# A routing chain reordered, an embedding product moved into it, a job table moved behind it, and another order of splitting at the end

### What is the reference?

```python
def moe_swiglu(v, w_router, wg, wu, wd):          # second layer: top 2 of 8 experts
    logits = (v @ w_router).astype(jnp.float32)
    probs = jax.nn.softmax(logits, axis=-1)
    top_w, top_i = lax.top_k(probs, TOP_K)
    top_w = top_w / jnp.sum(top_w, axis=-1, keepdims=True)
    gates = jnp.sum(jax.nn.one_hot(top_i, N_EXPERTS, dtype=jnp.float32) * top_w[..., None], axis=-2)
    y = jnp.zeros(v.shape, jnp.float32)
    for e in range(N_EXPERTS):
        y = y + gates[..., e:e + 1] * swiglu(v, wg[e], wu[e], wd[e]).astype(jnp.float32)
    return y.astype(v.dtype)
...
        v = rmsnorm(h, norm_ffn[i])
        h = h + ffn                                # dense in layer 0, moe_swiglu in layer 1
        gate = jax.nn.sigmoid(rmsnorm(h, norm_ple[i]) @ w_ple_gate[i])
        h = h + (p[i] @ w_ple_proj[i]) * gate      # the embedding product is p[i] @ w_ple_proj[i]
    return rmsnorm(h, norm_final)
```

### Which lines change?

In the routing chain VectorE no longer makes the low part of a weight unit ahead of the logits, ScalarE loads its table of exponentials earlier, the low half of the normalised tokens is made in four pieces around the selection, and the gates are worked out after the first job's 0/1 matrix. The second layer's embedding product is made there too, in four parts (`embed`), and kept in `hn`. The table of the further jobs is worked out on VectorE in four places of the first job, and the number of jobs is read after that job. At the end y's first half is split and scattered for both token tiles before its second, h is turned in two steps, and the split of the next weight unit lies after that on VectorE.

```diff
-            order += [("logitsT", "v"), ("logits", "v"), ("rank", "v")]
-            order += [(("pp", 1, n), "v") for n in range(3)]
+            order += [("logitsT", "v"), ("logits", "v"), (("pp", 1, 0), "a"), (("pp", 1, 1), "a"), ("rank", "v")]
+            order += [(("pp", 1, 2), "a"), (("pp", 1, 3), "a")]
             order += [(("normT", 5, b), "v") for b in range(4)]
...
+                embed(0)
+                embed(1)
...
                 mm(bank[:, 16:24], ones, m[:, 8:16], start=False, stop=True).then_inc(filled, 1)
+                embed(2)
+
+            def embed(n):
+
+                tokens(psum[PP_BANK[n]], rows(split(U0[("pp", 1)])), (PH[:, 1, :, :], PL[:, 1, :, :]), 2,
+                       slice(n * FG, (n + 1) * FG)).then_inc(filled, 1)
...
-                pe.wait_ge(ys_ready, nj)
-                scatter(0, (2, 3))
-                scatter(1, (0, 1))
-
-            def ple(L, base, further, jobs=0):
+                for half in range(2):
+                    if half:
+                        pe.wait_ge(ys_ready, nj)
+                    else:
+                        pe.wait_ge(y_low_half, 1)
+                    for t in range(NT):
+                        place = PICKT[:, t * P:(t + 1) * P]
+                        bank, at = psum[(2, 0)[t] + half][:, :], slice(half * 512, (half + 1) * 512)
+                        mm(bank, place, YH[:, at], start=True, stop=False)
+                        mm(bank, place, YL[:, at], start=False, stop=True).then_inc(scat_full, 1)
+
+            def ple(L, gates, further, jobs=0):
                 if L:
                     last_job_end(jobs)
-                    pe.wait_ge(e_silu, 4 * jobs)
-                w = rows(split(base, further))
-                for n in range(4):
-                    if L and n == 2:
-                        last_scatter(jobs)
-                    if L and n == 3:
-                        pe.wait_ge(scat_done, 4 * jobs + 4)
-                        for b in range(4):
-                            turn_h(b, b)
-                    tokens(psum[4 + n], w, (PH[:, L, :, :], PL[:, L, :, :]), 2,
-                           slice(n * FG, (n + 1) * FG)).then_inc(filled, 1)
-                    if not L and n < 2:
-                        pe.wait_ge(h_piece, H_PIECE["down", n])
-                        for b in (2 * n, 2 * n + 1):
-                            turn_h(b, LEFT[b])
+                    last_scatter(jobs)
+                    for c in range(2):
+                        pe.wait_ge(scat_done, 4 * jobs + 2 * c + 2)
+                        for b in (2 * c, 2 * c + 1):
+                            turn_h(b, 4 + b)
...
+                    embed(3)
+                    job(0, first=True)
                     pe.wait_ge(table_ready, 1)
                     nj = NE + nc.tensor.value_load(JT[0:1, 15:16], min_val=0, max_val=NJMAX - NE)
...
-                act.wait_ge(used_up, PER_JOB * nj - 1)
-                high(UE + 1, PER_JOB // RING * nj)
                 act.wait_ge(used_up, PER_JOB * nj)
                 y_high(0)
                 y_high(1)
-                high(UE + 2, PER_JOB // RING * nj)
+                high(UE + 1, PER_JOB // RING * nj)
...
+                    fn(WARM[:, 1:2], WARM[:, 0:1], ACT.Exp)
                     act.wait_ge(rstd_ready, 5)
-                    for t in range(NT):
+
+                    def normalised_high(t):
                         fn(NH[:, t, :], h[:, t, :], ACT.Copy, scale=STAT[:, 2, 4, t:t + 1]).then_inc(nh_ready, 1)
+
+                    def embedded(n):
+                        bank = take(("pp", 1, n), PP_BANK[n])
+                        fn(hn[:, :, n * FG:(n + 1) * FG], bank[:, :].rearrange("p (a n) -> p a n", a=2),
+                           ACT.Copy).then_inc(emptied["a"], 1)
+
+                    normalised_high(0)
                     act.wait_ge(rt_shift, 1)
                     for t in range(NT):
                         fn(RT[:, 2, t * 8:(t + 1) * 8], RT[:, 1, t * 8:(t + 1) * 8], ACT.Exp,
                            accum_out=RT[:, 3, t:t + 1]).then_inc(rt_exp, 1)
+                    normalised_high(1)
+                    follow(("out", L, 3))
+                    for n in range(3):
+                        embedded(n)
                     gather_high(0)
+                    embedded(3)
+                    follow(("pp", L))
+                    job(0, first=True)
...
-                low(U0[("out", L, 3)] + SPLIT_RING)
+                if L == 0:
+                    low(U0[("out", L, 3)] + SPLIT_RING)
...
+                def normalised_low(t, half):
+
+                    at = slice(half * 512, (half + 1) * 512)
+                    dve.wait_ge(nh_ready, t + 1)
+                    stt(NL[:, t, at], h[:, t, at], STAT[:, 2, 4, t:t + 1], NH[:, t, at].bitcast(F32),
+                        ALU.mult, ALU.subtract).then_inc(hn_ready, 1)
+
+                normalised_low(0, 0)
...
+                normalised_low(0, 1)
+                normalised_low(1, 0)
+                normalised_low(1, 1)
...
-                    nc.vector.tensor_copy(JC[:, 0:NE, t], place[:, 8 * t:8 * t + 8])
-                    last = nc.vector.tensor_copy(JC[:, 0:NE, 2 + t], gates[:, 8 * t:8 * t + 8])
+                    last = nc.vector.tensor_copy(JC[:, 0:NE, 2 + t], RT[:, 13, 8 * t:8 * t + 8])
                 link(last)
 
-            def further_jobs():
...
+                else:
+                    overfull()
...
+                y_low(0, 2 * nj - 1).then_inc(y_low_half, 1)
+                y_low(1, 2 * nj).then_inc(ys_ready, 1)
+                for half in range(2):
+                    for t in range(NT):
+                        add_to_h(t, half, (2, 0)[t] + half, 4 * nj + 2 * half + t - 3)
                 low(UE + 1, PER_JOB * nj)
-                y_low(0, 2 * nj - 1)
-                y_low(1, 2 * nj).then_inc(ys_ready, 1)
-                for t in range(NT):
-                    for half in range(2):
-                        add_to_h(t, half, (2, 0)[t] + half, 4 * nj + 2 * t + half - 3)
...
+                    if L:
+                        tt(HS[:, n % 2, :].rearrange("p (a n) -> p a n", a=2), hn[:, :, n * FG:(n + 1) * FG],
+                           SG[:, n % 2, :].rearrange("p (a n) -> p a n", a=2), ALU.mult).then_inc(gated_step, 1)
+                        dve.wait_ge(gated_step, n + 1)
...
-                    further_jobs()
+                    route_gates()
+                    low(U0[("out", L, 3)] + SPLIT_RING)
                     gather_low(0)
+                    low(U0[("pp", L)] + SPLIT_RING)
+                    job(0, first=True)
...
```

More of the change, by code:

```diff
@@ L151, in taking_order @@
     order = product_order()
[L152 to L162, removed]
+    pp = [x for x in order if x[0][:2] == ("pp", 0)]
+    turned = [x for x in order if x[0][:2] == ("normT", 3)]
+    order = [x for x in order if x not in pp + turned]
+    at = order.index((("pg", 0, 0), "a"))
+    order[at:at] = pp[0:2] + turned[0:1] + pp[2:3] + turned[1:2] + pp[3:4] + turned[2:4]
     return order
@@ L342, in trunk_kernel @@
         ys_ready = sem("exp_y_split")
+        y_low_half = sem("last_y_first_half_split")
+        gated_step = sem("last_gate_applied")
         scat_full = sem("scatter_full")
@@ L360, in trunk_kernel @@
                 UNITS += [("dd", ND - 1), ("pp", L)] + [("pg", L, n) for n in range(4)]
+            else:
+                UNITS += [("pp", L)]
         U0 = {u: n for n, u in enumerate(UNITS)}
         UE = len(UNITS)
-        TAIL = [("pp", 1)] + [("pg", 1, n) for n in range(4)]
+        TAIL = [("pg", 1, n) for n in range(4)]
+        PP_BANK = (6, 7, 0, 1)
         NSMALL = 9
@@ L872, in ple @@
+            def ple(L, gates, further, jobs=0):
                 if L:
                     last_job_end(jobs)
-                    pe.wait_ge(e_silu, 4 * jobs)
-                w = rows(split(base, further))
-                for n in range(4):
-                    if L and n == 2:
-                        last_scatter(jobs)
-                    if L and n == 3:
-                        pe.wait_ge(scat_done, 4 * jobs + 4)
-                        for b in range(4):
-                            turn_h(b, b)
-                    tokens(psum[4 + n], w, (PH[:, L, :, :], PL[:, L, :, :]), 2,
-                           slice(n * FG, (n + 1) * FG)).then_inc(filled, 1)
-                    if not L and n < 2:
-                        pe.wait_ge(h_piece, H_PIECE["down", n])
-                        for b in (2 * n, 2 * n + 1):
-                            turn_h(b, LEFT[b])
+                    last_scatter(jobs)
[3 more added lines that the diff above has]
+                            turn_h(b, 4 + b)
+                else:
+                    w = rows(split(U0[("pp", 0)]))
+                    for n in range(4):
+                        tokens(psum[4 + n], w, (PH[:, 0, :, :], PL[:, 0, :, :]), 2,
+                               slice(n * FG, (n + 1) * FG)).then_inc(filled, 1)
+                        if n < 2:
```

(111 more changed lines are left out.)

5 lines of the change are left out of this document (2 added, 3 removed).

### What did one profiled run look like?

The page is one execution under the profiler, slowest core; times in us unless marked ns, Lnnn a source line. Parts: engine busy times, 40 slices in busy tenths (PEclk is TensorE's granted clock), DMA queues, the critical chain, the costliest instruction groups (busy, mean ns, idle before and its releaser), DMA issues.

```text
span 1750.6 us, 24703 instructions
## 1 busy us (share of the span) xinstructions
PE 1657.1 (95%) x9365; PEld 1462.1 (84%) x9365; DVE 1375.9 (79%) x1310; ACT 1083.6 (62%) x1104; POOL 126.5 (7%) x160
## 2 busy tenths in 40 slices
PE   7979799999999787899999999999999999999987
PEld 6978699999999677788888888888888888888877
DVE  5587865555647977788898898998998988988975
ACT  5553544343745435577777777777777777777765
POOL 0027400000000860000000000000000000000000
PEclk9995899999999689799999999999999999999999
DMA  9530056656465004499999999999999999999970
GB/s 322 170 121 1 1 168 195 191 190 190 135 183 167 1 1 145 174 383 336 380 355 345 374 362 342 375 357 343 369 367 344 359 358 360 358 338 370 365 280 25
DMA packets 180915, 446.43 MB, mean 255 GB/s; under 512 B 8044, under 2 KB 82424, under 8 KB 180856
## 3 DMA queue, kind: packets, MB, share of 16 engines
q1 hardware_dynamic: 180856, 445.61, 71.6%
HBM read 444.54 MB, written 1.05 MB: 255 GB/s over the span
## 4 chain that ended last, share of the span: by engine, by line
PE 62%; DVE 3%; issue 1%; ACT 1%; DVEq 0%; ACTq 0%
PE bank L542 18%; PE bank L544 18%; PE bank L543 18%; PE bank L767 2%; PE bank L777 1%; PE bank L652 1%; PE bank L639 1%; ACT W L941 1%; DVE X L1547 0%; DVE X L1427 0%; DVE X L1440 0%; PE bank L796 0%; PE bank L797 0%; DVE W L1343 0%; DVE X L1450 0%
## 5 line engine op out<-in xcount | busy, mean ns | idle before, releaser
L1343 DVE TENSOR_TENSOR W<-ring,W 128x2048 fp32r<-128x2048 f32 x421 | 963.3, 2290 | 259.3 <-ACT W L941 257.6
L941 ACT ACTIVATE W<-ring 128x2048 fp32r<-128x2048 f32 x421 | 806.4, 1917 | 347.2 <-PE bank L544 346.8
L542 PE MATMUL bank<-W,VH 128*128 128x512 f32 x896 | 352.2, 393 | 0.5 <-DVE W L1343 0.5
L544 PE MATMUL bank<-W,VL 128*128 128x512 f32 x896 | 349.5, 390 | 0.0
L543 PE MATMUL bank<-W,VH 128*128 128x512 f32 x896 | 349.2, 390 | 0.0
L542 PE MATMUL bank<-W,HH 128*128 128x512 f32 x536 | 211.1, 394 | 4.6 <-DVE HL L1739 4.6
L544 PE MATMUL bank<-W,HL 128*128 128x512 f32 x536 | 209.5, 391 | 0.0
L543 PE MATMUL bank<-W,HH 128*128 128x512 f32 x536 | 209.5, 391 | 0.0
L544 PEld LDWEIGHTS bank<-W,VL 128*128 128x128 f32 x896 | 168.5, 188 | 35.4
L542 PEld LDWEIGHTS bank<-W,VH 128*128 128x128 f32 x896 | 168.7, 188 | 35.1 <-issue 0.9
L543 PEld LDWEIGHTS bank<-W,VH 128*128 128x128 f32 x896 | 168.6, 188 | 33.9
(11 more groups left out here) (251 smaller groups left out, 2301.2 us busy)
## 6 DMA issues: line engine op xcount, KB each, us to landing
ring<-in_w_exp_gate_dram SPq DMA_DIRECT2D x112, 1024.0 KB, 5.6
ring<-in_w_exp_up_dram SPq DMA_DIRECT2D x112, 1024.0 KB, 5.4
ring<-in_w_exp_down_dram SPq DMA_DIRECT2D x112, 1024.0 KB, 5.3
ring<-in_w_in_dram SPq DMA_DIRECT2D x34, 1024.0 KB, 5.7
ring<-in_w_dense_gate_dram SPq DMA_DIRECT2D x11, 1024.0 KB, 5.4
ring<-in_w_dense_up_dram SPq DMA_DIRECT2D x11, 1024.0 KB, 5.3
ring<-in_w_dense_down_dram SPq DMA_DIRECT2D x11, 1024.0 KB, 5.0
ring<-in_w_out_dram SPq DMA_DIRECT2D x8, 1024.0 KB, 6.0
```

The costliest lines, as they stand in the source:

```text
L542: mm(out, left[0], right[0], start=start, stop=False, skip_group_check=True)
L544: return mm(out, left[1], right[0], start=False, stop=stop, skip_group_check=True)
L941: fn(W[:, n % SPLIT_RING, 0, :], ring[:, n % RING, :], ACT.Copy).then_inc(high_ready, 1)
L1343: tt(W[:, s, 1, :], ring[:, n % RING, :], W[:, s, 0, :].bitcast(F32), ALU.subtract).then_inc(split_ready, 1)
```

### How fast was the old version?

| | |
|---|---|
| median of three runs | 1752.06 us (1746.76 to 1752.73) |
| profiled execution, its span | 1752.28 us, 1750.6 us |
| busy PE / DVE / ACT | 95% / 79% / 62% of the span |
| mean granted TensorE clock | 0.955 of full speed |
| last product of the router, in the trace | starts at 695.25 us |
| first gather product, first expert product | 708.49 us, 715.55 us |
| end of the last expert product, start of the last sigmoid | about 1707.6 us, 1740.75 us |

### What did the forecast say?

The jobs keep TensorE full, so the change acts on the two stretches where it waits. Routing 8.3 + end 1.5 - further jobs' table 0.8 = 9 us won, giving 1743 us, range 1738 to 1749.

### Faster or slower?

Run time stayed within half a per cent, down by 0.47%.

| | before | after |
|---|---|---|
| median, 10 runs each | 1751.07 us (1746.65 to 1753.62) | 1743.7 us (1740.0 to 1744.94) |
| ratio after to before | | 0.9953, 95% interval 0.9942 to 0.9964 |
| profiled execution, its span | 1752.28 us, 1750.6 us | 1743.69 us, 1741.9 us |
| mean granted TensorE clock | 0.955 | 0.961 |

The account below looks back on a forecast made before the run.

Parts of the forecast that it names:

- The routing: Routing stretch: 5 + 3.5 + 1.2 - 1.4, about 8.3 us won.
- a case given 0.47: Whole kernel: the changed time lies within 0.5% of the time before; chance 0.47.
- The chain ahead of the gather: Routing: weight unit's low part and most of the tokens' low half leave the chain; gather starts about 5 us sooner, near 703.5.
- The clock stays at 2.4 GHz: Routing: embedding's products fill much idle time, so the clock probably holds; 3.5 us on the gather, 1.2 us on first expert products.
- The strongest way to the other side: Routing: thin rank products let the clock fall before the gather; only some 4 us won, 1748 us; within 0.5% had chance 0.47.
- The last embedding part ahead of the first job: Routing: the last part of twelve products stands ahead of the first job and costs 1.4 us.
- The table of exponentials loaded early: Routing: with the weight unit's low part off the chain and this early load, the selection ends about 3.5 us sooner.
- The table of the further jobs: First job: about 5 us of VectorE work lands where VectorE has little slack; 0.8 us given back.
- The end: End of the kernel: gate products start some 2.5 us sooner, less 1 us for a lower clock after the pauses: 1.5 us.
- The forecast's 1 us for the clock: End of the kernel: 1 us taken off the gain for a lower clock after the pauses.

### Why was the prediction right, and where two of its terms were not?

The main cause: the kernel went from 1751.07 to 1743.7 us, by 7.4 us, nearly all of it at the routing, through two things that add. One weight unit's split left the chain ahead of the router's logits; put back alone it costs 3.6 us (1747.27 us). The second layer's embedding product, moved into the waits of the selection, keeps TensorE at 2.4 GHz; with its products cut to one in twelve (the thinned kernel), so with 5 us less work, the kernel took 1748.03 us, 4.3 us more, of which the trace shows 3.6 at the routing. With both taken back it took 1751.02 us, the time of before (ratio 0.9998, 0.9985 to 1.0011).

The routing gave 7.7 us in the traces, of 8.3 forecast. The forecast of the whole was 1743 us, 9 us less than 1752; the gain by the medians is 7.4 us. That the time came out within 1 us owes 1 us to luck, since the three executions that it started from had a median of 1752.06 us and ten have 1751.07. The ratio 0.9953 lies within 0.5%, a case given 0.47 against 0.5 for more.

- **The chain ahead of the gather, 5 us sooner: right.** The gather was forecast for 703.5 us and started at 703.81, 4.68 us sooner than before. Of this the split is 3.6 us; the rest, about 1.1 us, goes to the pieces of the low half, the later gates and the early table together, and no run parts these.
- **The clock stays at 2.4 GHz, 3.5 us on the gather and 1.2 us on the first expert products: right.** The gather took 3.76 us instead of 7.06, and 1.25 us were won on the products behind it. The granted clock was 1.00 from 690 to 716 us, where it had been 0.50 from 699 to 716. It is the embedding's products that do it, not the shorter chain: with one in twelve of them left, TensorE waited 3.4 us for the selection, the clock fell to 0.50 and the gather took 7.06 us again. The strongest way to the other side, that the thin rank products would let the clock fall ahead of the gather (1748 us), didn't come about, as the waits between the pieces had shrunk to 0.8 us or less. Its sum was also off: with a gather won by 5 us alone, 2.6 us for the last embedding part, 1.5 won at the end and 0.8 given back, 3.1 us are left and not some 4, so near 1749 us. In the page "TensorE: Matmul & The Clock Gate", Part 1, the Trainium skill says that "the default state is throttled, and activity releases the throttle", and its section on HAM oscillation tells of kernels that pay for each wait between batches of products; the thinned kernel shows such a wait. On the release this case agrees in part: with the split put back the clock returned 3.5 us after it fell, under the embedding's products, but in the thinned kernel the gather, 7.06 us without a pause, ended as it began, at 1.2 GHz.
- **The last embedding part ahead of the first job, 1.4 us lost: right.** Its twelve products took 1.48 us (707.40 to 708.88 us). The four parts together earn more than they cost: the kernel with one product of twelve was slower. This one part stands behind the gather and can't have helped it; no run moved it elsewhere.
- **The table of exponentials loaded early, which with the split gone was to end the selection 3.5 us sooner: about right, but not free.** The rank products behind the selection began at 700.36 us instead of 703.38, 3.0 us sooner. The load took 1.28 us at 695.30 us and now lies on the chain itself: the first half of the tokens' high part waits behind it, and the exponentials began at 697.75 us, 0.4 us after VectorE had their input ready (697.35 us). Before, it ran at 699.07 us and ended 0.68 us before it was needed, beside the split. No run put it back, so what it is worth isn't shown. The Trainium skill gives about 1283 ns for such a load ("ScalarE: Activation LUTs", What ACT_TABLE_LOAD costs), and the trace agrees.
- **The table of the further jobs, 0.8 us given back: mis-sized in cost, and its benefit missed.** The pieces cost 1.2 us: from the first to the second turning of hidden rows the job took 34.75 us instead of 33.54, and 33.53 with the table back in one piece. But the step treated the move as a cost alone. With the table back ahead of the gathered tokens' low parts the kernel took 1748.51 us, 4.8 us more. The sum came out all the same, because it took the first expert product to follow the gather at once, which holds only with the table moved. Before the change VectorE ended the table just as the slow gather's first half came in (its low parts started at 713.66 us, the first expert product followed the gather at once), so the table cost nothing then; the faster gather is worth most of its gain only together with this move.
- **The end, 1.5 us: right in the sum, by two misses that cancel.** The gate products (h, turned, by the gate weights) were to start 2.5 us sooner, less 1 us for a lower clock after the pauses. They started 1.6 us sooner (8.06 us after y's high half instead of 9.69), and in the profile of the changed kernel the clock stayed at 1.00. That was luck, as far as is known: the end is the same code in four of the other kernels, and in two of them (the ones with thinned embedding products) the clock was 0.50 for about 3 us under the gate products, and the stretch from y's high half to the last sigmoid took 32.71 and 32.83 us, nearly the 32.93 of before, instead of 31.37. What decides it no run shows. The forecast's 1 us for the clock is real, then, and falls due in some executions. Of the order and the missing embedding product, the order is the larger: with the old order and the embedding still gone from the end, the gate products started 9.93 us after y's high half. By an estimate from that one profile the order is worth about 1 us and the 5.6 us of the embedding, of which the forecast took half to lie under the split of y, about 0.65 us; the rest of them lay under VectorE's work.
- **A half microsecond that nobody forecast.** In the last job the products behind a wait of 4.57 us were back at 2.4 GHz sooner in the profile after than in the one before, 12.54 us against 13.00 from the last turning of hidden rows to y's high half; other executions had 12.37 to 13.74. It is in the 8.7 us between the profiled spans and is no effect of the change.

### What carries over to other kernels?

Products that other work needs later can be put into the waits of a serial chain even if they lie partly on it: here about 1.5 us of them on the chain bought 4.3 us net (3.6 us in the trace of the routing), as the gather and the first products behind it ran at twice the clock. When one engine on a chain gets faster, look at what had just been hidden behind it: a table of 5 us on VectorE cost nothing beside a gather of 7.06 us and 4.8 us beside one of 3.76 us. And judge what leaves a stretch by which engine holds that stretch: 5.6 us of products taken from an end that VectorE set brought nothing without a new order on VectorE, as the longer wait that they left let the clock fall.

### What did the runs show of the hardware?

- Back-to-back work didn't always bring the clock back. In the kernel with one embedding product in twelve left (the thinned kernel) the gather kept TensorE busy for the whole of 704 to 708 us (4.00 of 4.00) at a clock of 0.50 and took 7.06 us; the clock came back only with the expert products behind it, near 711.5 us, as before the change. With the split put back, the embedding's products began at 2.4 GHz behind a wait of 4.21 us, ran at 1.2 GHz from 700.9 to 704.4 us, and the granted clock was 0.95 from 704 to 708 us.
- The other way round, the same gather kept the clock when it began at 2.4 GHz: 3.76 us at a clock of 1.00 in the changed kernel, and 3.52 us in the loop before the change.
- How long the products behind one and the same wait of 4.57 us in the last job stayed slow differed between executions: 4.2 us before, 3.2 us after the change, and the thinned kernel had a clock of 0.50 for the whole of 1695 to 1700 us. Behind the wait of 2.0 us ahead of the gate products the clock stayed at 1.00 in three executions (the changed kernel among them), was 0.50 at once for about 3 us in the thinned kernel, and fell only 1.5 us later in the kernel with both routing terms taken back. Differences of about a microsecond at the end of a single profile are therefore not to be read as an effect.
